# A new order of work, single-tile first loads, filler matmuls, and weight units sent in two halves

### What does this kernel compute?

```python
h = rmsnorm(x, norm_mix_g[l])
aq, ak, av, dq, dk, dv, dz, db, da, mq, gates = _split(h @ w_in[l], IN_SPLITS)
y_attn = windowed_gqa(...)          # 8 heads, |i - j| <= 128, relative bias, sink
y_dn = deltanet_branch(...)         # conv of 5 taps, chunks of 64, both directions
y_mem = memory_cross_attention(...) # 256 memory tokens
merged = g_attn * (y_attn @ w_br_attn[l]) + g_dn * (y_dn @ w_br_dn[l]) + g_mem * (y_mem @ w_br_mem[l])
x = x + merged @ w_out[l]
h = rmsnorm(x, norm_ffn_g[l])
u = dwconv_centred(h @ ffn_w_up[l], ffn_conv_w[l]) + ffn_conv_b[l]
u_gate, u_val = jnp.split(u, 2, axis=-1)
x = x + (jax.nn.silu(u_gate) * u_val) @ ffn_w_down[l]
```

### Which lines change?

Five things are changed. `WALK` is a new table, and two squares of x stand later in the order of ScalarE and GpSimd. x is loaded in eight transfers of one tile, each with its own semaphore. TensorE first does nine matmuls of 256 columns on a tile of ones, into a bank that isn't read, and one more ahead of tiles 1 and 2 of the first product. Each paced unit goes in two transfers of 64 partitions; each is handed over when the fifth half before it has landed, on one of eight semaphores in turn. `edge_o` is split into two steps that share one bank.

```diff
-X_LOADS = KT // 2
 X_AT = KT
-X_LOAD = 1032
+X_LOAD = X_AT + XW
 X_COLS = X_AT + KT * XW
+AHEAD, BETWEEN = 9, (1, 2)
...
 WALK = """
-1 baT 1 mxs.1 edge_a 4 mx.0 mx.1 bias_keys.0 bias_keys.1 2 nat.0.0 bias_keys.2 nat.0.1 2 bias_keys.3 nat.0.2 nat.0.3 5
-nat.0.4 gates_p 1 dnnorm.0 gates_s gates_a 2 kT dqT decs.1 gates_b 1 nat.1.0 1 dec.1 1 nat.1.1 1 nat.1.2 2 levw.1.0
-nat.1.3 nat.1.4 2 qsilu akvsq.0 levw.1.1 1 akvsq.1 akvsq.2 3 levy.1.1 2 levw.1.2 3 levy.1.2 3 anorm decs.2 1 levw.1.3
-dec.2 4 levy.1.3 root.a 2 anorm2 1 levw.2.0 levw.1.4 mqnorm 3 levw.2.1 levy.1.4 1 anorm3 root.mq 2 levy.2.1 levw.1.5 4
-levw.2.2 mqnorm2 levy.1.5 1 levy.2.2 3 uw.1 1 mknorm.0 1 mn.1 1 levw.2.3 1 mknorm.1 3 root.mk levy.2.3 3 decs.3 1
-levw.2.4 1 mknorm.2 1 dec.3 3 levy.2.4 qss 1 edge_k 2 levw.3.0 levw.2.5 qn levw.3.1 2 edge_n levy.2.5 2 mkT 1 uw.2
-levy.3.1 aT levw.3.2 1 mqT levy.3.2 1 mn.2 mscore decs.4 1 attn_s.0 levw.3.3 dec.4 1 attn_m.0 levy.3.3 2 attn_e.0
-mscale levw.4.0 2 levw.3.4 attn_d.0 mtrans levw.4.1 levy.3.4 2 levy.4.1 1 attn_p.0 levw.4.2 levw.3.5 1 mout levy.3.5
-levy.4.2 1 attn_o.0 levw.4.3 uw.3 attn_s.1 mn.3 levy.4.3 2 decs.0 1 attn_m.1 attn_e.1 levw.4.4 2 attn_d.1 2 dec.0
-levy.4.4 1 attn_p.1 levw.0.0 levw.4.5 1 levw.0.1 levy.4.5 1 attn_o.1 levy.0.1 2 uw.4 levw.0.2 4 mn.4 levy.0.2 state0 1
-zT edge_p 1 levw.0.3 chain.1 3 edge_q levy.0.3 chain.2 2 levw.0.4 1 edge_m chain.3 1 levy.0.4 1 chain.4 1 levw.0.5 2
-chain.5 levy.0.5 chain.6 1 uw.0 6 scanv 2 scans 2 edge_o 1 oT 2 oss 10
+baT mxs.1 1 edge_a 4 mx.0 3 mx.1 bias_keys.0 bias_keys.1 nat.0.0 nat.0.1 nat.0.2 nat.0.3 bias_keys.2 6 bias_keys.3 2
+nat.0.4 gates_p dnnorm.0 gates_s gates_a 2 kT dqT decs.1 gates_b nat.1.0 3 nat.1.1 dec.1 2 nat.1.2 1 levw.1.0 nat.1.3
+nat.1.4 2 akvsq.0 qsilu levw.1.1 akvsq.1 2 akvsq.2 1 levy.1.1 3 levw.1.2 3 levy.1.2 2 anorm decs.2 2 levw.1.3 dec.2 3
+levy.1.3 1 root.a 1 anorm2 2 levw.2.0 levw.1.4 1 mqnorm 2 levw.2.1 levy.1.4 anorm3 root.mq 2 levy.2.1 3 levw.1.5 1
+levw.2.2 1 levy.1.5 1 mqnorm2 3 uw.1 levy.2.2 mknorm.0 2 mn.1 1 levw.2.3 mknorm.1 4 root.mk 1 levy.2.3 2 mknorm.2 1
+decs.3 levw.2.4 4 dec.3 1 levy.2.4 2 qss edge_k levw.3.0 levw.2.5 1 levw.3.1 1 qn edge_n 2 levy.2.5 2 mkT uw.2
+levy.3.1 aT mqT 1 levw.3.2 mn.2 1 levy.3.2 mscore decs.4 1 attn_s.0 levw.3.3 dec.4 1 attn_m.0 attn_e.0 1 levy.3.3 1
+mscale 1 levw.4.0 2 levw.3.4 attn_d.0 mtrans levw.4.1 levy.3.4 1 levy.4.1 attn_p.0 levw.3.5 1 levw.4.2 levy.3.5 2 mout
+levy.4.2 attn_o.0 levw.4.3 uw.3 attn_s.1 mn.3 levy.4.3 2 decs.0 1 attn_m.1 attn_e.1 levw.4.4 1 attn_d.1 3 dec.0 1
+levy.4.4 attn_p.1 levw.0.0 levw.4.5 1 levw.0.1 attn_o.1 levy.4.5 1 levy.0.1 2 levw.0.2 uw.4 1 levy.0.2 zT 3 edge_p 1
+mn.4 1 levw.0.3 3 state0 chain.1 edge_q levy.0.3 chain.2 2 levw.0.4 chain.3 1 levy.0.4 edge_m 2 chain.4 1 levw.0.5 2
+chain.5 levy.0.5 chain.6 uw.0 5 scanv 4 scans 2 edge_s 1 edge_o oT 2 oss 10
 """
 
 
@@ -274,7 +274,7 @@
...
-    order = [("x0",), ("xs", 0), ("xs", 1), ("xs", 2), ("xs", 3)] + pieces("dn", 0) + [("sq", 2), ("sq", 3)] + pieces("bap")
+    order = [("x0",), ("xs", 0), ("xs", 1), ("xs", 2), ("xs", 3), ("sq", 2)] + pieces("dn", 0) + [("sq", 3)] + pieces("bap")
...
-ON_THE_WAY, PACED = 3, range(RAW_N, U_OF[("up", 0), 0] + RAW_N + sum(RAW_MORE))
+ON_THE_WAY, WAYS, PACED = 5, 8, range(RAW_N, U_OF[("up", 0), 0] + RAW_N + sum(RAW_MORE))
+LOADED_NTH = {u: sum(RAW_PLACE[w][0] == RAW_PLACE[u][0] for w in range(u + 1) if w not in PACED) for u in range(len(UNITS)) if u not in PACED}
...
+        def rows_landed(u, lower):
+
+            if u not in PACED:
+                return raw_loaded[RAW_PLACE[u][0]], 16 * LOADED_NTH[u]
+            nth, way = divmod(2 * (u - RAW_N) + lower, WAYS)
+            return way_landed[way], 16 * (nth + 1)
+
+        def landed(engine, u):
+
+            engine.wait_ge(*rows_landed(u, 0))
+            if u in PACED:
+                engine.wait_ge(*rows_landed(u, 1))
...
-                if u in PACED:
-
-                    slot_, _, nth_ = RAW_PLACE[u - ON_THE_WAY]
-                    sync.wait_ge(raw_loaded[slot_], 16 * nth_)
-                sync.dma_start(raw_of(u), W["stream"][u]).then_inc(raw_loaded[slot], 16)
+                if u not in PACED:
+                    sync.dma_start(raw_of(u), W["stream"][u]).then_inc(raw_loaded[slot], 16)
+                    return
+                for lower in range(2):
+
+                    sync.wait_ge(*rows_landed(*divmod(2 * u + lower - ON_THE_WAY, 2)))
+                    rows = half_rows[lower]
+                    sync.dma_start(raw_of(u)[rows], W["stream"][u, rows]).then_inc(rows_landed(u, lower)[0], 16)
 
             done = min(RAW_N, n_units)
             load_unit(0)
-            for t in range(X_LOADS):
-                n = min(X_LOAD, X_COLS - X_LOAD * t)
-                sync.dma_start(xt[:, X_LOAD * t:X_LOAD * t + n], W["xs"][t, :, 0:n]).then_inc(x_in[t], 16)
+            for k in range(KT):
+                c0 = X_AT if k else 0
+                sync.dma_start(xt[:, c0 + XW * k:X_LOAD + XW * k], W["xs"][k, :, c0:X_LOAD]).then_inc(x_in[k], 16)
...
+            def keep_busy(n, width):
+
+                for _ in range(n):
+                    mm(db[0][0:CHUNK, 0:width], ones[:], ones[:].unsqueeze(1).to_broadcast([P, width // CHUNK, CHUNK]), start=True, stop=True)
...
+                        if key == ("dn", 0) and n == 0 and kt in BETWEEN:
+                            keep_busy(1, 2 * CHUNK)
...
+            pe.wait_ge(ones_made, 1)
+            keep_busy(AHEAD, 4 * CHUNK)
...
                     t = a[0]
-                    act.wait_ge(x_in[t], 16)
                     for k in (2 * t, 2 * t + 1):
+                        act.wait_ge(x_in[k], 16)
                         activation(hT_hi[:, k, :], x_of(k), ACT.Identity, scale=xt[:, k:k + 1]).then_inc(part_hi, 1)
-                    if t == 1:
-                        activation(x_sq[:, 2:4, :], x_pair(1), ACT.Square).then_inc(x_sq_act, 1)
                 elif st == ("sq", 3):
+                    activation(x_sq[:, 2:4, :], x_pair(1), ACT.Square).then_inc(x_sq_act, 1)
                     activation(x_sq[:, 6:8, :], x_pair(3), ACT.Square).then_inc(x_sq_act, 1)
```

More of the change, by code:

```diff
@@ L206 @@
            "mqT": 1, "mkT": 2, "mscore": 2, "mtrans": 2, "mout": 1, "decs": 1, "dec": 2, "mn": 2, "edge_k": 1, "edge_q": 1,
-           "chain": 2, "scanv": 4, "scans": 3, "zT": 1, "edge_o": 1, "oT": 1, "oss": 1, "mgT": 1, "h2T": 1, "upT": 1}
+           "chain": 2, "scanv": 4, "scans": 3, "zT": 1, "edge_s": 1, "oT": 1, "oss": 1, "mgT": 1, "h2T": 1, "upT": 1}
 def d_fills(st):
@@ L586, in encoder_layer @@
         raw_loaded = [signal(f"raw_loaded{i}") for i in range(RAW_N + sum(RAW_MORE))]
+        way_landed = [signal(f"way_landed{i}") for i in range(WAYS)]
         hi_made, lo_made, unit_used = signal("hi_made"), signal("lo_made"), signal("unit_used")
@@ L590, in encoder_layer @@
         act_step, dve_step, pool_step, pe_step = (signal(n) for n in ("act_step", "dve_step", "pool_step", "pe_step"))
-        x_in = [signal(f"x_in{t}") for t in range(X_LOADS)]
+        x_in = [signal(f"x_in{k}") for k in range(KT)]
         ident_in, params_in, consts_in, mem_in, gmem_in, ba_in, table_in, bias_out, bias_in, xo_in, gffn_in, stored = (signal(n) for n in (
@@ L703, in area_fills @@
             return [D_FIRST[st] + i for i in range(d_fills(st))]
+        def rows_landed(u, lower):
[7 more added lines that the diff above has]
+                engine.wait_ge(*rows_landed(u, 1))
         def wait_for_unit(engine, u):
-            slot, _, nth = RAW_PLACE[u]
-            engine.wait_ge(raw_loaded[slot], 16 * nth)
+            landed(engine, u)
             before = HI_PLACE[u][1]
@@ L915, in product_piece @@
                 if kind == "down":
-                    slot, _, nth = RAW_PLACE[u]
-                    pe.wait_ge(raw_loaded[slot], 16 * nth)
+                    landed(pe, u)
                     down_tiles(banks[0], raw_of(u), k0, first, final).then_inc(g_full if final else unit_used, 1)
@@ L1145, in scans, with edge_outputs @@
                 last.then_inc(d_full, 1)
[L1147 to L1153, removed]
+            def edge_outputs(channels):
+                bank = db[D_FIRST[("edge_s",)] % D_N]
+                for c in channels:
                     for e in range(2):
@@ L1159, in edge_o @@
                             last = mm(bank[q, o:o + 1], S_end[q, 1 - e, c, :], edge[q, 6, e, c:c + 1], start=False, stop=True)
-                last.then_inc(d_full, 1)
+                return last
+            pe.wait_ge(ones_made, 1)
+            keep_busy(AHEAD, 4 * CHUNK)
             for st in order:
@@ L1379, in _ @@
                     last.then_inc(d_full, 1)
+                elif kind == "edge_s":
+                    d_claim(f)
+                    pe.wait_ge(edge_ready, 1)
+                    for d in range(2):
+                        evacuated(D_FIRST[("scans",)] + d)
+                    edge_outputs((0, 1))
                 elif kind == "edge_o":
```

(15 more changed lines are left out.)

### Where does the old version spend its time?

How to read it: one execution, slowest core, us unless ns; L and a number is a source line. 1 busy time by engine, 2 the same in 40 slices (tenths; PEclk the granted TensorE clock), 3 DMA queues, 4 the chain that set the end, 5 groups by cost and what they waited for, 6 DMA issues and landing times.

```text
span 407.7 us, 13584 instructions; the slowest of 8 cores (398.6 to 407.7 us)
## 1 busy us (share of the span) xinstructions
PE 382.3 (94%) x5912; PEld 235.0 (58%) x5912; DVE 209.0 (51%) x490; ACT 154.9 (38%) x343; POOL 72.3 (18%) x75
## 2 busy tenths in 40 slices
PE   0999999997999999999999799988999999999995
PEld 0668786495546777665676486645656544444531
DVE  3839978496267977727736422554442103333410
ACT  4645644659166335244423221111041214433500
POOL 2410000854404413405302620000000000000000
PEclk9999999998899999999999869999999999999999
DMA  7995354651364313181533937987988899999981
GB/s 222 306 334 177 105 137 141 226 185 51 111 215 146 100 61 105 55 265 49 158 105 116 279 128 234 304 292 229 311 300 279 268 281 315 339 335 334 307 306 27
DMA packets 23413, 83.96 MB, mean 206 GB/s; under 512 B 2595, under 2 KB 3387, under 8 KB 23227
## 3 DMA queue, kind: packets, MB, share of 16 engines
q1 hardware_dynamic: 23355, 83.10, 62.8%
HBM read 82.82 MB, written 0.27 MB: 204 GB/s over the span
## 4 chain that ended last, share of the span: by engine, by line
PE 47%; DVE 2%; issue 2%; ACT 1%; DVEq 0%
PE g_bank L879 14%; PE g_bank L883 7%; PE g_bank L862 5%; PE g_bank L869 4%; PE d_bank L1036 2%; PE g_bank L871 2%; PE d_bank L1055 2%; PE d_bank L1294 2%; PE d_bank L1111 2%; PE d_bank L849 1%; PE d_bank L1040 1%; DVE st_s L2005 1%; ACT sc L1641 1%; PE d_bank L1096 1%; PE d_bank L1303 1%
## 5 line engine op out<-in xcount | busy, mean ns | idle before, releaser
L967 PE MATMUL g_bank<-hT_hi,w_hi 128*128 128x512 f32 x64 | 26.7, 417 | 9.1 <-ACT hT_hi L1551 8.5
L1735 DVE TENSOR_TENSOR w_lo<-raw,w_hi 128x1024 fp32r<-128x1024 f32 x18 | 25.0, 1391 | 18.7 <-ACT w_hi L1430 18.6
L2084 DVE TENSOR_TENSOR wx<-d_bank,cst 128x256 f32<-128x256 f32 x50 | 19.4, 421 | 27.6 <-PE d_bank L1040 24.7
L879 PE MATMUL g_bank<-raw,ho 128*32 128x512 f32 x224 | 31.2, 630 | 0.0
L2168 DVE SCALAR_TENSOR_TENSOR u_c<-d_bank,par,u_c 128x64 f32<-128x64 f32 x44 | 9.5, 278 | 40.0 <-ACT u_c L1707 40.0
L967 PE MATMUL g_bank<-hT_lo,w_hi 128*128 128x512 f32 x64 | 26.1, 408 | 1.0 <-DVE hT_lo L1867 1.0
L967 PE MATMUL g_bank<-hT_hi,w_lo 128*128 128x512 f32 x64 | 26.0, 407 | 0.0
L1816 DVE SCALAR_TENSOR_TENSOR dnc<-dnq,par,dnc 128x512 f32<-128x512 f32 x32 | 24.1, 752 | 3.4 <-ACT dnc L1484 2.6
L2096 DVE TENSOR_TENSOR yx<-yx,d_bank 128x256 f32<-128x256 f32 x48 | 17.9, 415 | 11.5 <-PE d_bank L1055 11.4
L1672 ACT COPY yx<-d_bank 128x256 f32<-128x256 f32 x25 | 9.2, 370 | 37.0 <-PE d_bank L1040 36.8
L1430 ACT CAST w_hi<-raw 128x1024 fp32r<-128x1024 f32 x18 | 18.8, 1049 | 9.4 <-DMA raw<-in_stream 5.8
(11 more groups left out here) (475 smaller groups left out, 820.2 us busy)
## 6 DMA issues: line engine op xcount, KB each, us to landing
raw<-in_stream SPq DMA_DIRECT2D x66, 512.0 KB, 4.9
raw_more<-in_stream SPq DMA_DIRECT2D x21, 512.0 KB, 6.3
raw_hi<-in_stream SPq DMA_DIRECT2D x15, 512.0 KB, 5.6
raw_chain<-in_stream SPq DMA_DIRECT2D x9, 512.0 KB, 8.6
raw_late<-in_stream SPq DMA_DIRECT2D x9, 512.0 KB, 12.0
raw_mem<-in_stream SPq DMA_DIRECT2D x8, 512.0 KB, 6.0
raw_nat<-in_stream SPq DMA_DIRECT2D x8, 512.0 KB, 5.9
raw_kt<-in_stream SPq DMA_DIRECT2D x8, 512.0 KB, 10.9
```

The source lines that it names most:

```text
L879: last = mm(bank[OWN * h + q:OWN * h + q + 32, :], own[:, q:q + 32], w[:, 512 * h:512 * h + 512], start=first, stop=final)
L967: last = mm(banks[0][:, :], w[:, k, :], x_[:, kt, :], start=start, stop=stop)
L1735: v.tensor_tensor(lo_of(u), raw_of(u), hi_of(u).bitcast(F), ALU.subtract).then_inc(lo_made, 1)
L2084: ins = v.tensor_tensor(w, heads(filled(f + g)[:, 0:256]), pairs, ALU.mult)
```

### What were the times without the change?

| | us |
|---|---|
| median of 3 runs | 409.72 |
| lowest, highest | 408.52, 410.18 |
| the profiled execution's own time | 409.52 |
| its span on the slowest core (core 1) | 407.7 |
| spans of the 8 cores | 398.6 to 407.7 |
| busy: PE, DVE, ACT, POOL (share of the span) | 94%, 51%, 38%, 18% |

### What was expected?

TensorE, busy in 94% of the span, was taken as the bound nearly everywhere. From 409.7 us, 1.2 for the start and 1.0 for shrinking issue waits were subtracted, giving 407.5 us, range 404.3 to 410.3.

### Faster or slower?

Slower: a run takes 1.1% more time than it did.

The changed kernel takes 414.08 us (median of 4 runs, 412.25 to 417.37), the kernel before 409.95 us (median of 4 runs). The ratio is 1.011 with a 95% interval of 1.0059 to 1.016: about 4 us slower. The profiled execution took 412.25 us, its slowest core (core 2) spans 410.1 us, the others 405.5 to 409.5 us.

What follows compares the result with a forecast made beforehand.

Steps and rivals of the forecast that it cites:

- The halved transfers: Paced weight loads: 1.25 MB on the way in place of 1.5 MB, TensorE not waiting for them, worth near zero.
- The strongest way to the other side: Less on the way lowers the rate in stretches of 300 GB/s and more; TensorE waits at first up-projections, clock falls: 412.5 us.
- The end of the first product: At the start: it would end near 15.2 us in place of 17.3, about 2 us earlier through the filler matmuls.
- The next product: After the first product: keeps about 1.3 us of its gain, its weights being cast only at 15.71 us; 1.2 us counted.
- The new table: New order in the middle of the kernel: counted as zero, with 1.5 us either way.
- The issue waits: TensorE's unexplained waits, 2.1 us in a 30 us stretch at clock 0.83 costing about 5 us: shrinking given 1 us.

### Why was the prediction wrong?

The prediction was 407.5 us, in a range of 404.3 to 410.3; measured were 414.08 us. **The main cause is which partitions the two transfers of a unit take.** With lower and upper 64 partitions each byte keeps the DMA engines about a third longer; with even and odd partitions, one line changed, the same kernel took 402.3 us. Put into the kernel before, the lower and upper halves alone made it 2.4% slower (419.9 us against 409.05). With whole units and the rest of the change the kernel took 406.0 us, 0.6% less than before; the halves turned that into 1.1% more.

**The halved transfers were counted as worth nothing, and this step failed.** It argued that the sync queue mostly waits for TensorE to free slots, 95 us at one line, so the loads had slack. The slack was real, but it was measured at the old cost of a byte: a DMA share of 0.85 at 277 GB/s between 300 and 330 us. The question of what a transfer to 64 neighbouring partitions costs was never asked. It costs 0.54 of the engines' time for 129 GB/s, where a whole unit costs 0.40, and then 0.85 x 0.54 / 0.40 is 1.15: more than there is. The engines are saturated from 230 us on, at 230 to 245 GB/s. The quantity that falls behind is consumed only at the end, where TensorE takes a unit every 0.86 us and used to live on what had been loaded ahead; the last stretch, from the first matmul of the last product (`down`) to the end, grew from 23.7 to 34.4 us.

The cause fits a page of the Trainium skill, "SBUF — State Buffer", section "Door 1: The DMA port swizzle": partitions 0 to 63 reach 8 of the 16 ports of SBUF, 64 to 127 the other 8, and by the formula given there the even ones reach all 16, as do the odd ones. The traces agree in direction: lower and upper halves slow, even and odd not. The page gives about 218 GB/s as the most for 8 ports. That figure is for one transfer to one side; here halves of both sides were on the way in turn, and the cores moved 230 to 242 GB/s between 300 and 330 us. No run here looked at the ports themselves; what is shown is that, with the number and the size of the transfers unchanged, the choice of partitions makes the loss.

**The strongest way to the other side was named, with the wrong mechanism.** It said that less on the way would lower the rate in the stretches that move 300 GB/s and more, and priced it at 412.5 us. The rate did fall, but not by the amount on the way: with eight halves on the way in place of five the rate stayed at 227 to 252 GB/s between 300 and 330 us, and the kernel took 428.6 us at the least. The place of the wait was wrong too: not the first up-projections, which start at 313 us on core 2, but `down`, from 378 us on, some 150 us after the engines are first saturated. TensorE's granted clock was 1.00 there. That 412.5 us is near the 414.08 measured is luck.

**The end of the first product was near, partly for another reason, and too much of it was carried on.** The prediction had the first product end near 15.2 us; on core 2 its last matmul of 0.39 us starts at 15.35. It had the last tiles of x cast no earlier than before, since the bytes are the same, and gave the whole gain of 2 us to the filler matmuls. But the last cast of x ends 1.4 us earlier for the median core (14.1 us against 15.5), and the product 2.2 us earlier (15.8 against 18.0). No run separates the single-tile loads from the filler matmuls. The next product was said to keep 1.3 us and the kernel 1.2. With the start alone (old table, whole units) TensorE was 1.8 us ahead at the small product before the second one, 0.5 us ahead at the transposes of the keys, where it waits 1.76 us for GpSimd as before, and the kernel didn't become faster (ratio 1.010, 1.0011 to 1.0189).

**The new table was counted as zero, and it is not.** Start and table together, with whole units, took 406.0 us (ratio 0.9937, 0.9894 to 0.9981), the start alone 1.0% more than the kernel before. The median core then came to the transposes of the keys 2.9 us early, not 0.5, and on core 3 it waited 0.90 us there, not 1.76. By these ratios the table is worth about 1.6% (1.010 / 0.9937) when the start is new, and 0.3% to 3% by the far ends of the two intervals; how much of it the old start would have let through wasn't run.

**The issue waits, in which the profile names no releaser, were hoped to shrink with less on the way, which was counted as 1 us.** In the changed kernel they didn't: 4.7 us for the median core against 4.5. Less was on the way in bytes (1.25 MB against 1.5), but at the lower rate these bytes need as long: between 230 and 330 us some 5.6 us from issue to landing in both kernels. Where the rate is intact, less on the way does help: with even and odd partitions the median core waited 3.7 us with 1.25 MB on the way and 9.7 us with 2 MB, and the kernel took 402.3 and 411.2 us. Even and odd halves were also faster than whole units with 1.5 MB on the way (402.3 us against 406.0, with issue waits of 3.7 and 5.4 us), though the intervals of the two against the kernel before touch (0.9748 to 0.9904, and 0.9894 to 0.9981).

### What carries over to other kernels?

When a transfer is cut in two, look at the DMA share and the GB/s together in a stretch that isn't saturated: share divided by rate is what a byte costs, and it shows a bad cut long before any engine waits. If a load of 128 partitions is to be cut by partitions, let each part take every second one, not the lower and the upper half; this was run on loads from HBM in rows of 4 KB. And slack in a load stream ("it mostly waits for slots") is slack only at the present cost of a byte; multiply the share by the ratio of the costs before calling a change of the transfers free.

### What did the runs show of the hardware?

- 64 neighbouring partitions against every second one, both as 256 KB in rows of 4 KB: DMA share 0.54 against 0.40 at 129 GB/s. Saturated, the first moved 230 to 242 GB/s on each of the 8 cores (300 to 330 us), the second 304 to 330 GB/s (290 to 310 us, eight halves on the way, on the four cores where hardly a whole unit was among them). The Trainium skill, "DMA: Bandwidth & Descriptors", section "Rules for kernel authors", advises one transfer of 128 partitions instead of two to disjoint halves. The run on lower and upper halves agrees (2.4% slower); with even and odd partitions two transfers cost only a little more of the engines' time than one. Between 230 and 310 us the share for each 100 GB/s was 0.32 for the median core, against 0.31 with whole units before and 0.41 with lower and upper halves.
- TensorE's waits without a named releaser were longest where the transfers ahead took longest to land (medians between 230 and 330 us): 3.7 us for the median core at 5.1 us to landing, 9.7 at 6.2, 22.0 at 8.8. In between it isn't so regular: at 5.5 to 6.0 us the other five kernels had 4.5 to 6.7 us of them, in no order. The profile's instruction queue (47 packets, 0.77 MB over the span) shares the DMA engines with the weights. That TensorE waits there for its own instructions behind the weights is a possible reason; no run here tests it.
- With such waits the clock fell too: in the kernel with 22 us of them TensorE was busy 24.7 and 24.2 us in two windows of 30 us on one core and its granted clock there was 0.83; over the whole span it was 0.97 on average over the cores, against 0.99 in the changed kernel.
- At the start the granted clock doesn't show that TensorE is slow: in the kernel before, on core 1, it reads 1.00 from 9 to 13 us, where most matmuls of 512 columns take 0.63 us, and 1.00 from 13 to 17 us, where most take 0.39. In the changed kernel, after filler matmuls from 0.94 us on, the first one took 0.47 us.
